# Value tiles before key tiles, memory tokens loaded in quarters, in the head of a hybrid decoder step on eight cores

## The diff under test

The value tiles come first and the key tiles second. The memory tokens are loaded in four quarters instead of two halves, each behind the weights of a tile, with two waits of the load queue that hold later loads back until the first quarter and the second tile's weights have landed. ScalarE and VectorE split one quarter of the tokens per tile. A value tile of the first half waits for its own quarter only. The split products are issued for every tile with the high weights first; the interleaved first key tile and its two groups of four dummy matmuls are gone, and the opening group has 21 instead of 26. Banks, the place of the memory sum, of the row sum and of the copies of the values out of PSUM are moved with it.

```diff
...
 LOG1P_TERMS = 9
-WARM_UP, FILL = 26, 4
+WARM_UP = 21
 Y_CUT = 5
...
 EARLY_TILES = [("q", i) for i in range(KT)]
-KV_TILES = [("k", i) for i in range(KT)] + [("v", i) for i in range(KT)]
+KV_TILES = [("v", i) for i in range(KT)] + [("k", i) for i in range(KT)]
 OWN_TILES = ([("mz", i) for i in range(KT)] + [("z", i) for i in range(ZT)]
...
     if t < AT_DT_PRODUCT - 2:
-        return (NTH[t] + 3) % 5
+        return (NTH[t] + 1) % 5
     return NTH[t] % 2 if t < T_OUT else (0, 1, 4)[NTH[t] % 3]
...
-AT_MEM_SUM = T_KV + 2
+AT_MEM_SUM = T_KV + 4
 AT_OWN_SUM = T_KV + 7
...
 def at_low(k): return AT_DT_PRODUCT + 1 + (k + 1) // 2
-AT_ROW_SUM = AT_SQUARE + KT + 1
+AT_ROW_SUM = AT_SQUARE + KT + 2
 AT_DT, AT_SUFFIX = -1, 6
...
         mem_sq = kv_room[:, 2048:4096].rearrange("p (t m) -> p t m", m=NM)
-        own_sq = kv_room[:, 2048:2048 + KT * W].rearrange("p (t m) -> p t m", m=W)
+        own_sq = kv_room[:, 0:KT * W].rearrange("p (t m) -> p t m", m=W)
         xdt, xdd, y_own = (kv_room[:, i * 512:(i + 1) * 512] for i in range(3))
...
         own_in, norm_in = sem("own_in"), sem("norm_in")
-        mem_in = [sem(f"mem_in{i}") for i in range(2)]
+        mem_in = [sem(f"mem_in{i}") for i in range(4)]
         small_in, par_in, ones_in, consts_in = (sem(n) for n in ("small_in", "par_in", "ones_in", "consts_in"))
...
             sp.dma_start(par[:, C_NW:C_FN], par_d[:, C_NW:C_FN]).then_inc(norm_in, 16)
-            for h in range(2):
-                sp.dma_start(keys_t[:, halves[h], :], mem_d[:, halves[h], :]).then_inc(mem_in[h], 16)
-            for t in range(1, 4):
-                load(t)
+            def load_mem(j):
+                sp.dma_start(keys_t[:, 2 * j:2 * j + 2, :], mem_d[:, 2 * j:2 * j + 2, :]).then_inc(mem_in[j], 16)
+            load_mem(0)
+            load(1)
+            load_mem(1)
+            sp.wait_ge(mem_in[0], 16)
+            load(2)
+            load_mem(2)
+            sp.wait_ge(w_loaded[1], 16)
+            load(3)
+            load_mem(3)
+            load(4)
             sp.dma_start(x_own, x_own_d).then_inc(own_in, 16)
-            for t in range(4, 6):
-                load(t)
+            load(5)
             for i in range(4):
...
+            def high_mem(j):
+                act.wait_ge(mem_in[j], 16)
+                for k in (2 * j, 2 * j + 1):
+                    act.activation(mem_hl[:, k, 0, :], keys_t[:, k, :], ACT.Copy, scale=pc_of(C_MN, k)).then_inc(mem_high, 1)
             def high_row(s):
...
             act.wait_ge(norm_in, 16)
-            for h in range(2):
-                act.wait_ge(mem_in[h], 16)
-                for k in range(halves[h].start, halves[h].stop):
-                    act.activation(mem_hl[:, k, 0, :], keys_t[:, k, :], ACT.Copy, scale=pc_of(C_MN, k)).then_inc(mem_high, 1)
+            high_mem(0)
...
                     high_kv(u + 1)
-                if u == 0:
+                if u < 3:
+                    high_mem(u + 1)
+                if u == 2:
                     act.activation(mem_sq, keys_t, ACT.Square).then_inc(mem_squared, 1)
...
                     act.wait_ge(mem_added, 1)
+                    act.wait_ge(mem_low, KT)
                     act.activation(own_sq, x_own, ACT.Square).then_inc(own_squared, 1)
...
                     act.activation(rs_row[:, 512:PRE], m2[:, 0:PRE - 512], ACT.Sqrt, scale=1.0 / D, bias=eps[:]).then_inc(row_root, 1)
-                if kind == "v" and i % 4 == 3:
-                    act.wait_ge(own_done, t + 1)
+                if u in (AT_MEM_SUM + 2, T_KV + KT):
+                    half = int(u == T_KV + KT)
+                    act.wait_ge(own_done, T_KV + 4 * (half + 1))
                     act.wait_ge(mem_rs, 2)
                     for m in range(2):
-                        act.activation(vals[:, m, i // 4 * 512:(i // 4 + 1) * 512], value_bank(i // 4, m), ACT.Copy,
+                        act.activation(vals[:, m, half * 512:(half + 1) * 512], value_bank(half, m), ACT.Copy,
                                        scale=rs_mem_tok[:, m:m + 1]).then_inc(v_kept, 1)
...
+            def low_mem(j):
+                for k in (2 * j, 2 * j + 1):
+                    dve.wait_ge(mem_high, k + 1)
+                    dve.scalar_tensor_tensor(mem_hl[:, k, 1, :], keys_t[:, k, :], pc_of(C_MN, k), mem_hl[:, k, 0, :].bitcast(F32),
+                                             ALU.mult, ALU.subtract).then_inc(mem_low, 1)
             low_kv(0)
             dve.wait_ge(norm_in, 16)
-            for k in range(KT):
-                dve.wait_ge(mem_high, k + 1)
-                dve.scalar_tensor_tensor(mem_hl[:, k, 1, :], keys_t[:, k, :], pc_of(C_MN, k), mem_hl[:, k, 0, :].bitcast(F32),
-                                         ALU.mult, ALU.subtract).then_inc(mem_low, 1)
+            low_mem(0)
...
                     low_kv(u + 1)
-                if u == 0:
+                if u < 3:
+                    low_mem(u + 1)
+                if u == 3:
...
                 finishes = t >= 0 and not by_scalar(t) and last_out(t)
-                if u == AT_MEM_SUM + 1:
-                    for first in range(AT_MEM_SUM):
-                        finish(first)
                 if finishes and TILES[t][0] != "c" and t >= AT_MEM_SUM:
...
                 pe.wait_ge(kv_high, t - T_KV + 1)
-                if t == 0:
-                    pe.wait_ge(*low_of(t))
-                    for k in range(KT):
-                        pe.wait_ge(mem_high, k + 1)
-                        pe.matmul(out, chunk(kv_hi[r], k), mem_hl[:, k, 0, :], start=k == 0, stop=False)
-                        pe.matmul(out, chunk(kv_lo[r], k), mem_hl[:, k, 0, :], start=False, stop=False)
-                        pe.wait_ge(mem_low, k + 1)
-                        mm = pe.matmul(out, chunk(kv_hi[r], k), mem_hl[:, k, 1, :], start=False, stop=k == KT - 1)
-                        if k == KT // 2 - 1:
-                            keep_warm(FILL)
-                    return mm
                 for k in range(KT):
...
                 r, (half, j) = (t - T_KV) % KV_SLOTS, divmod(TILES[t][1], 4)
-                if j == 0:
-                    pe.wait_ge(*read_of(T_OF["k", KT - 1] - 2 * (1 - half)))
                 pe.wait_ge(kv_high, t - T_KV + 1)
                 for i in range(2):
+                    if half == 0:
+                        pe.wait_ge(mem_high, 2 * j + i + 1)
+                        pe.wait_ge(mem_low, 2 * j + i + 1)
                     for m in range(2):
...
-                pe.wait_ge(v_kept, 2)
-                pe.wait_ge(*read_of(T_OF["q", 2]))
+                pe.wait_ge(*read_of(T_OF["q", 3]))
                 pe.wait_ge(dt_weighed, 1)
...
                     pe.wait_ge(own_scaled, KT)
-                    pe.wait_ge(v_kept, 2)
-                if t == T_Q + 3:
-                    pe.wait_ge(v_kept, 4)
+                if kind == "k" and bank_of(t) < 4:
+                    pe.wait_ge(v_kept, (3, 4, 1, 2)[bank_of(t)])
                 if kind == "oa" and i == 0:
...
                 {"k": kv_tile, "v": value_tile}.get(kind, own_tile)(t).then_inc(own_done, 1)
-                if t == 0:
-                    keep_warm(FILL)
                 if 0 <= s < N_MAIN:
...
                 if t == AT_OWN_SUM:
```

## The program it belongs to

```python
def rmsnorm(x, w):
    xf = x.astype(jnp.float32)
    y = xf * lax.rsqrt(jnp.mean(xf * xf, axis=-1, keepdims=True) + EPS)
    return (y * w.astype(jnp.float32)).astype(x.dtype)

def mem_kv(mem, mem_norm_w, w_mem_kv):            # mem: 256 tokens x 1024
    kv = rmsnorm(mem, mem_norm_w) @ w_mem_kv      # w_mem_kv: 1024 x 2048
    k, v = jnp.split(kv, 2, axis=-1)
    ...
u = rmsnorm(x, norm_w)
proj = u @ w_in          # then three branches, merged; the prompt prefix is needed for the scan's state
```

## The kernel as it stood

| | |
|---|---|
| median of 3 runs | 612.49 us (612.31 to 613.9) |
| profiled execution, its own time | 613.01 us |
| span of its slowest core (core 4) | 610.8 us |
| spans of the 8 cores | 607.8 to 610.8 us |
| TensorE (PE) busy | 600.5 us, 98% of the span |
| VectorE (DVE) busy | 333.8 us, 55% |
| ScalarE (ACT) busy | 192.7 us, 32% |
| chain that ended last | PE 96%, DMA 1%, DVE 1%, issue 1% |

### Profiler output for the unedited kernel

How to read it: one execution, slowest core, us unless ns; L and a number is a source line. 1 busy time by engine, 2 the same in 40 slices (tenths; PEclk the granted TensorE clock), 3 DMA queues, 4 the chain that set the end, 5 groups by cost and what they waited for, 6 DMA issues and landing times.

```text
span 610.8 us, 12935 instructions; the slowest of 8 cores (607.8 to 610.8 us)
## 1 busy us (share of the span) xinstructions
PE 600.5 (98%) x4646; PEld 586.2 (96%) x4646; DVE 333.8 (55%) x655; ACT 192.7 (32%) x315; POOL 110.7 (18%) x115
## 2 busy tenths in 40 slices
PE   7999999999999999999999999999999999999995
PEld 7998899999999999999999999999999999999995
DVE  3779578474343377466647547664643664654112
ACT  5467632242424242124412112441232252401012
POOL 0000012121111131133214113321311340120001
PEclk8999999999999999999999999999999999999999
DMA  7997655565224334354333345433334443779991
GB/s 220 335 322 251 210 205 211 195 204 194 91 87 165 102 115 133 127 189 123 134 120 127 129 131 166 137 136 124 130 130 131 158 119 105 259 214 302 295 302 68
DMA packets 28733, 105.33 MB, mean 172 GB/s; under 512 B 3936, under 2 KB 5632, under 8 KB 28160
## 3 DMA queue, kind: packets, MB, share of 16 engines
q1 hardware_dynamic: 28528, 103.99, 51.6%
q10 hardware_dynamic: 144, 0.52, 0.2%
HBM read 99.66 MB, written 4.85 MB: 171 GB/s over the span
## 4 chain that ended last, share of the span: by engine, by line
PE 96%; DMA 1%; DVE 1%; issue 1%; ACT 0%; DVEq 0%; SPq 0%; ACTq 0%
PE xp L1233 37%; PE ob L1215 33%; PE xp L1215 5%; PE m L1269 4%; PE m L1262 3%; DMA kv_room<-mem 1%; PE ob L1177 1%; PE m L1346 1%; PE xp L1192 1%; PE ob L1192 1%; PE xp L1177 1%; PE ob L1180 1%; PE xp L1197 1%; PE ob L1197 1%; PE xp L1249 1%
## 5 line engine op out<-in xcount | busy, mean ns | idle before, releaser
L1215 PE MATMUL ob<-u_own,raw 128*128 128x129 f32 (+1 forms) x1408 | 172.6, 276 | 0.5 <-DVE own_q L783 0.3
L1215 PEld LDWEIGHTS ob<-u_own,raw 128*128 128x128 f32 x1408 | 165.4, 191 | 4.2 <-issue 4.1
L706 POOL TENSOR_TENSOR row_lo<-raw,row_hi 128x256 fp32r<-128x256 f32 x80 | 72.3, 904 | 376.1 <-ACT row_hi L550 376.0
L1233 PE MATMUL xp<-u_hi,row_hi 128*128 128x344 f32 x480 | 108.3, 334 | 0.0
L1233 PE MATMUL xp<-u_hi,row_lo 128*128 128x344 f32 x480 | 101.7, 320 | 0.0
L1233 PE MATMUL xp<-u_lo,row_hi 128*128 128x344 f32 x480 | 101.6, 320 | 0.0
L861 DVE SCALAR_TENSOR_TENSOR room<-room,par_sb 128x1028 f32<-128x1028 f32 x60 | 83.7, 1395 | 25.5 <-ACT room L570 21.3
L550 ACT ACTIVATE row_hi<-raw 128x256 fp32r<-128x256 f32 x80 | 33.1, 414 | 197.4 <-PE xp L1233 190.2
L1233 PEld LDWEIGHTS xp<-u_lo,row_hi 128*128 128x128 f32 x480 | 80.7, 188 | 0.0
L1233 PEld LDWEIGHTS xp<-u_hi,row_lo 128*128 128x128 f32 x480 | 80.4, 188 | 0.0
L1233 PEld LDWEIGHTS xp<-u_hi,row_hi 128*128 128x128 f32 x480 | 77.2, 189 | 0.0
(11 more groups left out here) (281 smaller groups left out, 650.7 us busy)
## 6 DMA issues: line engine op xcount, KB each, us to landing
raw<-w_main SPq DMA_DIRECT2D x80, 640.0 KB, 3.9
raw<-w_out SPq DMA_DIRECT2D x44, 512.0 KB, 5.5
raw<-w_head SPq DMA_DIRECT2D x23, 512.0 KB, 10.3
x_row_sb<-x_row SPq DMA_DIRECT2D x4, 896.0 KB, 13.5
kv_room<-cs_rows SPq DMA_DIRECT2D x4, 512.0 KB, 5.2
kv_room<-mem SPq DMA_DIRECT2D x2, 512.0 KB, 9.0
own<-keys SPq DMA_DIRECT2D x1, 1024.0 KB, 5.5
own<-vals SPq DMA_DIRECT2D x1, 1024.0 KB, 7.5
```

The costliest lines, as they stand in the source:

```text
L706: pool.tensor_tensor(row_lo[r][:], raw[t % RAW_SLOTS][:, KT * P:], row_hi[r][:].bitcast(F32), ALU.subtract).then_inc(row_low, 1)
L1215: mm = pe.matmul(bank(t)[:, 0:n], raw[t % RAW_SLOTS][:, k * P:(k + 1) * P], v, start=k == 0 and first_out(t), stop=k == KT - 1 and last_ou ...
L1233: mm = pe.matmul(xp[:, p, 0:PIECE], wt, u[:, k, p * PIECE:(p + 1) * PIECE], start=k == 0 and n == 0, stop=k == KT - 1 and n == 2)
```

## A guess before measuring

The prediction took TensorE to bound the kernel from 10.63 us on, after a wait for memory tokens. Gross gain 4.2 us, less 1.0, 1.0, 0.6 and 0.3, gave 1.3 us faster: 611.2 us, range 609.2 to 613.0.

## Timing with the edit

The edit hardly moved the run time (+0.45%).

Before and after were timed six times each on the same chips. The changed kernel takes 615.11 to 615.87 us in its undisturbed runs, against a median of 612.45 us before: a ratio of 1.0045, 95% interval 1.0028 to 1.0062, so it is slower by about 2.8 us.

A forecast was written before the change was run, and what follows sets the result against it.

The forecast's parts named there:

- What starts the head earlier, or takes work from it, should carry to the end almost whole: In the head: time gained there should reach the kernel's end almost whole, as TensorE is busy for 98% of the span.
- Removed: two groups of dummy matmuls inside the first tile, 2.57 us: First key tile before: taking out two dummy groups, 1.68 and 0.89 us on the chain, gains 2.57 us together.
- TensorE starts at about 9.0: First tile: with a token quarter landing about with the first weights, TensorE starts at about 9.0 instead of 10.63, gaining 1.6 us.
- A wait of 1.0 us: After the fifth tile: the token squares come after the fourth quarter, so their sum is waited for, 1.0 us given back.
- Low weights will come late: 1.0 us: Key tiles: eight key copies, 3.4 us, exceed VectorE's 2.7 us of room, so low weights come late, 1.0 us given back.
- The long reciprocals that hold the bank of the seventh query tile, 0.6 us: Query tiles: the long reciprocals come one tile later and hold a bank of the seventh, 0.6 us given back.
- The slow pace of the first tile, 0.3 us more than before: First tile: a slow stretch after the opening dummies costs wide matmuls about 0.3 us more than before.
- The way to a slower kernel, 614.7 us: Key tiles: crowded VectorE makes low weights late, 0.6 us eight times, beside 1.0 and 0.6: 6.4 us back; slower, chance 0.16.

## Looking back

### Why the prediction was wrong

The forecast was 611.2 us, 1.3 us faster, in a range of 609.2 to 613.0. Measured were 615.1 to 615.9 us, slower by 0.45% (interval 0.28% to 0.62%), about 2.8 us.

**The main cause.** TensorE starts earlier but then runs ahead of the data. In the new order each of the first four tiles needs 512 KB of weights and a token quarter of its own, 256 KB, which TensorE works off in 2.7 us; that is 768 KB in 2.72 us, or 289 GB/s by division, while the eight cores received 244 GB/s each from 10 to 15 us. In the old order a tile behind the first needed 512 KB in 2.88 us, 182 GB/s. On the slowest core the third tile waited 2.73 us, and the granted clock was 0.61 while it ran. With only the first token quarter loaded (768 KB less, so 512 KB in 2.72 us or 193 GB/s for tiles 2 to 4) and all work kept, the kernel took 611.63 us, 0.11% under the kernel before, instead of 0.45% over it, and the waits before the third and fourth tile shrank to 0.29 and 0.53 us on its slowest core. The two new waits of the load queue made most of the loss: one of them kept the queue from issuing anything from 2.87 to 7.10 us on the slowest core, and with the two alone taken out the ratio fell from 1.0045 to 1.0012 (interval 0.9999 to 1.0026), by some 2 of the 2.8 us, which leaves the new order about level with the old one and not ahead of it. Loading all tokens ahead of the weights did not help but moved the wait to weights: 3.4 to 4.9 us for the second tile, 617.66 us, a ratio of 1.0066.

- **"What starts the head earlier, or takes work from it, should carry to the end almost whole": the step that failed.** This step read a TensorE that is busy for 98% of the span as one that nothing else can limit. The DMA engines were about as busy as TensorE in the head before (share 0.99 from 10.63 to 26.80 us), and after its first tile the old order needed less per us of work (182 GB/s). The sum had no term for tiles 2 to 4 waiting for data, and none for the two new waits of the load queue. On the slowest core this omitted term measures 2.9 us (the second tile starts at 12.23 us, so its 2.72 us of work end at 14.95; the third starts at 17.84) and 1.7 us of slow clock (the third tile takes 4.41 us instead of 2.72).
- **Removed: two groups of dummy matmuls inside the first tile, 2.57 us: mis-sized.** Their duration was booked as their price. With them alone taken out of the kernel before it took 612.09 us, 0.11% less (interval 0 to 0.22%), some 0.7 us at the edge of the noise: TensorE waited 0.47 and 1.49 us for converted weights in their place.
- **"TensorE starts at about 9.0", 1.6 us gained: the start was near, the gain mis-sized.** It started at 9.39 us on the slowest core and between 8.0 and 9.7 on all. But the gain was counted from 10.63 us, the latest start of the eight cores before; the others started at 8.99 to 9.96, and the mean moved from 9.60 to 8.75 us, by 0.85.
- **"A wait of 1.0 us" for the sum of the token squares: right in kind.** The shown idle time is 0.55 us on core 5 and up to 1.55 on another (core 6), where the last quarter came late too.
- **"Low weights will come late: 1.0 us": right in size, not in its reason.** There are two stalls of 0.64 and 0.43 us, about the same on all eight cores. The prediction had VectorE overfull in that stretch (3.4 us of copies in 2.7 us of room); it was busy for 19.64 of 24.64 us. Shortening the key copies to 8 columns removed them, and where supply waits were steady (all tokens ahead) this was worth 1.2 us.
- **The long reciprocals that hold the bank of the seventh query tile, 0.6 us: smaller.** The seventh query tile waits 0.70 us where one waited 0.33 before.
- **The slow pace of the first tile, 0.3 us more than before: mis-sized, and on core 5 in the wrong place.** There the first tile ran at full pace and the third did not. On core 6, whose span is as long (613.3 us), the first tile did run slow, after a wait of 1.94 us: the second starts 4.00 us behind it, where a tile takes 2.72. The other six cores show no slow tile.
- **The way to a slower kernel, 614.7 us, was the wrong one.** It had VectorE late in all eight key tiles, 0.6 us each, and VectorE was late in two. (Its sum also left out the 0.3 us of the slow first tile.) That its time is close to the measured one is luck. Late loads were not named at all.

These sizes are read on single cores and overlap, so they do not add up to the 4.1 us between forecast and result. With the shortage gone the new order gained 0.11%, where the forecast had 0.21%: terms were booked too high on both sides of the sum.

What the profile had offered: the DMA share next to TensorE's in the first stretches, and one division, the bytes of a tile by its work. The Trainium skill (Perfetto Trace Analysis, "DMA Optimizations") says that smaller loads may let some start sooner, and that the whole may be done sooner if the DMA engines are generally idle. The first half shows here, in the start at 9.39 us. The condition of the second is not met: their share was 0.97 from 9.39 to 25.00 us, and the early start was given back.

What stays open: why the DMA engines, nearly as busy (mean shares of 0.94 after and 0.99 before), moved 244 GB/s from 10 to 15 us after and 314 before. The rate was also low without the queue's waits (265) and with one token quarter only (261), and high with all tokens ahead (329), so it goes with the order in which tokens and weights are issued; no run took it apart. The new tile order was not tried with the tokens in two halves, nor the quarters with the old order, so what the split alone costs is not shown. Nor was it tried how far a later place for the token sum would help.

### What to carry to other kernels

Before an order is changed so that TensorE can start earlier, divide the bytes that each of the next tiles needs by its work and compare with the rate at which loads arrive in that very stretch: a start that outruns the loads is paid back in waits, and in clock. A dummy matmul's duration is not its price; look at what the next real matmul would have waited for. A start-up shortage differs from core to core, and the slowest core is the one that is timed, so read several cores.

### What the runs showed of the hardware

The rate of loads at the start of the program is far from its later level: as a mean of eight cores it was 122 (after) and 134 GB/s (before) in the first 5 us, 256 from 5 to 10 us, 244 (after) or 314 (before) from 10 to 15 us, and about 320 from 20 to 25 us. One core's luck with it varies: the same tile order gives a first query tile at 57.76 us on core 0 and at 62.37 us on core 5 of one execution.

Two loads of one queue can land far apart: on core 5 of the changed kernel the third tile's weights were issued at 7.10 us and used from 13.01, its token quarter, half as large and issued at 7.47 us, from 16.59.

After waits of 2.73 us (core 5 of the changed kernel) and 3.4 us and more (all tokens loaded ahead, all cores) the next eight wide matmuls took 2.6 to 3.8 us instead of 1.98; after one of 2.36 us (core 1 of the changed kernel) they took 2.06. The length of the wait alone does not tell: after 1.94 us, right behind the opening dummies (core 6 of the changed kernel), they took 2.49, and after 1.60 us (core 6 of the run with the key copies shortened) 3.35, at a granted clock of 0.62. With all tokens loaded ahead, the granted clock of core 2 is 0.57 from 15 to 20 us, so for most of that stretch it was at the lower of its two levels, 1.2 GHz. The Trainium skill (TensorE: Matmul & The Clock Gate, "HAM oscillation — how this bites in real kernels") describes waits for loads between bursts of matmuls that send the clock back down; the trace agrees, with 3.28 us at a granted clock of 0.61 for matmuls that take 1.98, behind a wait for tokens.
